# Hybrid decoder step on one core: first top-k and its gathers ahead of the sample rows' second normalisation

## The chip, the cores and the metric

The kernel runs on 1 core of one Trainium2 chip. The metric is the time of one launch in device microseconds (us). Engines are named as the profile names them: PE (TensorE), DVE (VectorE), ACT (ScalarE), POOL (GpSimd), SP (SyncE). SPq and POOLq are the instructions by which SP and POOL issue DMAs.

## The reference

One inference step of a one-layer decoder over 256 prompt rows and 8 sample rows: adaLN modulation, a mixer (block-sparse attention over a paged cache beside an mLSTM), a residual with a layer norm, and then a PEER expert mixer. The change lies between the first layer norm and PEER:

```
x  = layer_norm(ALPHA * x + g1 * (mixed @ w_out), ln1_g, ln1_b)
h2 = standardize(x) * (1.0 + sc2) + sh2
f  = peer(h2, w_query, sub_keys, expert_u, expert_v)
x  = layer_norm(ALPHA * x + g2 * f, ln2_g, ln2_b)

def peer_rows(h, w_query, sub_keys, expert_u, expert_v):
    qry = (h @ w_query).reshape(R, 8, 2, 128)
    half = einsum('rpsd,snd->rpsn', qry, sub_keys)
    half_s, half_i = top_k(half, 16)                      # for each head and half
    cand_s = half_s[:, :, 0, :, None] + half_s[:, :, 1, None, :]
    cand_i = half_i[:, :, 0, :, None] * 128 + half_i[:, :, 1, None, :]
    best_s, best_j = top_k(cand_s, 16)                    # 16 experts for each row and head
    idx = take_along_axis(cand_i, best_j)
    act = gelu(einsum('rd,rpkd->rpk', h, expert_u[idx]))
    return einsum('rpk,rpkd->rd', softmax(best_s) * act, expert_v[idx])
```

Rows are independent of each other. Every row needs 8 x 16 rows of 4 KB of `expert_u` and as many of `expert_v`, 16,384 rows long each.

## The kernel before

Rows are handled in three tiles: t = 0 and t = 1 are 128 prompt rows each, t = 2 is the 8 sample rows. All is in program order, written out for each engine, with semaphores between engines; no scheduler moves anything.

**The PEER stage** is cut into 17 units: units 0 to 7 are the eight heads of tile 0, units 8 to 15 those of tile 1, and unit 16 holds the sample rows (8 rows x 8 heads x 16 experts, in 8 steps). A step k of unit n is one gather of `expert_u` (`gather_u(n, k)`) and one of `expert_v` (`gather_v(n, k)`), each 128 rows of 4 KB (512 KB) by an indirect DMA that POOL issues in `gather` (line 536). DVE multiplies a u row block with h2 and sums (`dots`, line 1773, one instruction for each step), turns the 16 sums into weights (`weights_of`), ACT builds a diagonal matrix from each weight (line 1320), and PE multiplies it with the v block and accumulates (`accumulate`, line 578, four records for each step).

**The slots.** There are 8 slots for u blocks and 8 for v blocks, in the four 16 KB blocks of the tile `ring`. The u slots lie where the two blocks of `w_out` were; they are free before this stage. Slots 0 to 3 of v lie in the block of the first part of `w_query` (`BQ`), slots 4 to 7 in that of the second (`BQ + 1`). PE frees them by adding 4 to `v_slot_free` (line 1000) after it has computed queries 0 to 3 for tiles 1 and 2, and again after queries 4 to 7. `gather_v(0, j)` waits for `v_slot_free` of j + 1. A u slot that is used again waits for `u_slot_free`, which the `dots` instruction that read it gives.

**The way there.** DVE runs `norm2(t)` for each tile (lines 1682 to 1695): residual, layer norm, standardisation and modulation to h2. Each `norm2` needs a reciprocal root twice, which POOL computes (`rsqrt(t)`, line 481, twice for each tile, waiting for `var_ready`). For t = 2 it reads modulation rows that SP loads from DRAM (`mods`) into `mod` (line 457, semaphore `ln1_in`), in the place that tile 1's rows had, so SP waits for `h2_ready` of 2. PE transposes h2 of a tile (`h2_T(t)`, line 586 by record) and multiplies it with `w_query`: first queries 0 to 3 of tile 0 alone, which yield the scores of unit 0 (`scores(0)`, two products into bank 0), then `h2_T(1)`, `scores(1)`, then it waits for `h2_T(2)`, and only then computes queries 0 to 7 for the rest of the rows (`queries`). DVE's `topk(n, part)` has 11 parts (lines 1715 to 1751) and ends with the indices of unit n (`idx_ready`). Units 0 and 1 have theirs before `dots(0)`; later ones lie between the steps of `dots`.

After `h2_ready` of 3 SP loads the third part of `w_query` (2 MB) and three vectors of 512 KB each (lines 460 to 463), 3.67 MB in all.

The order around the change was, on DVE: `norm2(0)`, `norm2(1)`, `norm2(2)`, a memset, `topk(0)`, `topk(1)`, `dots(0)`. On POOL: six `rsqrt`, then `gather_u(0, 0..15)`, then for each step one u gather of the next unit and one v gather of this unit.

## Time and profile before

| | us |
|---|---|
| median of 3 runs | 1151.73 |
| lowest, highest | 1148.32, 1151.9 |
| the profiled execution | 1152.14 |
| its span in the profile | 1150.3 |

| busy in the span | us | share |
|---|---|---|
| PE | 904.8 | 79% |
| DVE | 746.6 | 65% |
| POOL | 625.5 | 54% |
| ACT | 193.4 | 17% |

The span has three stretches: mixer and projections up to some 380 us, the passage with the two norms from there to about 434 us, and the gathers up to about 1120 us. The clock that PE was granted was 0.93 of full speed on average.

### The profile page before, as it was taken

Reading aid. Unit: us, or ns where it says so; the run is one execution under the profiler, and the core shown is the slowest. Engines: PE = TensorE matmul, PEld = TensorE weight load, DVE = VectorE, ACT = ScalarE, POOL = GpSimd, SP = SyncE. Lnnn points to the kernel's source line nnn. Section 1 sums busy time; section 2 is a strip of 40 time slices with the busy share of each in tenths; the row PEclk is TensorE's granted clock in tenths of the full one; section 3 lists DMA queues with packets and bytes.
Section 4 is the critical chain, followed back from the end, with each engine's and each line's share of the span. In section 5 each row is a group of like instructions: output and inputs, shape, how many; then the busy total and the mean of one; then the engine's idle time right before and its main releaser. Section 6 shows DMA issues by size and latency. Waiting matters only on the chain.

```text
span 1150.3 us, 10322 instructions
## 1 busy us (share of the span) xinstructions
PE 904.8 (79%) x2919; PEld 406.0 (35%) x2919; DVE 746.6 (65%) x1645; ACT 193.4 (17%) x575; POOL 625.5 (54%) x605
## 2 busy tenths in 40 slices
PE   2899993567779966899888877778777777777795
PEld 0565642124333355444334322223222222222231
DVE  2277888333526889766666766766886676676635
ACT  0111111371010021211110211111121021021012
POOL 0045557721000006777767677777677677777760
PEclk8799995688779988799899999999999999999998
DMA  9979999668999629999999999999999999999992
GB/s 327 380 259 378 386 392 346 226 252 276 305 356 364 234 76 373 409 409 408 406 409 409 409 409 409 410 408 409 409 411 409 409 409 409 409 409 402 409 361 80
DMA packets 141294, 413.02 MB, mean 359 GB/s; under 512 B 14731, under 2 KB 21648, under 8 KB 138132
## 3 DMA queue, kind: packets, MB, share of 16 engines
q0 software_dynamic: 76608, 278.97, 61.3%
q1 hardware_dynamic: 49524, 109.91, 26.5%
q10 hardware_dynamic: 15106, 23.49, 5.8%
q8 instruction: 24, 0.39, 0.1%
q14 instruction: 32, 0.26, 0.1%
HBM read 406.00 MB, written 6.37 MB: 359 GB/s over the span
## 4 chain that ended last, share of the span: by engine, by line
DMA 35%; POOL 20%; PE 16%; DVE 12%; issue 9%; SPq 6%; ACT 2%; ACTq 0%; DVEq 0%; PEldq 0%; POOLq 0%
POOL ring L536 19%; DMA ring<-in_expert_v,idx 15%; DMA ring<-in_expert_u,idx 8%; PE bank L578 8%; PE bank L575 7%; DMA ring<-in_cache_k 6%; DMA ring<-in_w_ada 4%; SPq L426 4%; DVE ring L1773 2%; SPq L421 2%; DVE ra L1424 1%; DMA ring<-in_cache_v 1%; PE bank L586 1%; DVE small L1689 1%; PE bank L582 1%
## 5 line engine op out<-in xcount | busy, mean ns | idle before, releaser
L578 PE MATMUL bank<-ring,mix 128*128 128x512 f32 (+1 forms) x1056 | 513.9, 619 | 117.6 <-DMA ring<-in_expert_v,idx 108.0
L1773 DVE CUSTOM_DVE_ANT_0 ring<-ring,bank 128x1024 f32<-128x1024 f32 x256 | 311.5, 1220 | 177.2 <-DMA ring<-in_expert_u,idx 176.3
L578 PEld LDWEIGHTS bank<-ring,mix 128*128 128x128 f32 (+1 forms) x1056 | 183.0, 188 | 436.1 <-DMA ring<-in_expert_v,idx 271.8
L536 POOL DMA_INDIRECT ring<-in_expert_u,idx x264 | 250.2, 948 | 110.8 <-issue 69.2
L536 POOL DMA_INDIRECT ring<-in_expert_v,idx x264 | 251.4, 952 | 89.2 <-issue 59.8
L1320 ACT ACTIVATE mix<-cst,small 128x128 f32<-128x128 f32 (+1 forms) x264 | 92.2, 392 | 254.1 <-PE bank L578 232.7
L493 POOL TENSOR_TENSOR ra<-ra 128x1024 f32<-128x1024 f32 x32 | 75.0, 2345 | 88.8 <-DVE ra L1424 88.8
L481 POOL TENSOR_TENSOR small<-small 128x1 f32<-128x1 f32 (+1 forms) x9 | 6.0, 672 | 174.8 <-DVE small L1692 148.5
L575 PE MATMUL bank<-ht,ring 128*128 128x264 f32 (+2 forms) x448 | 93.0, 371 | 5.0 <-DVE w L1414 2.6
L1424 DVE TENSOR_TENSOR ra<-ring,bank 128x2048 f32<-128x2048 f32 x32 | 73.1, 2287 | 36.2 <-PE bank L575 19.6
L575 PEld LDWEIGHTS bank<-ht,ring 128*128 128x128 f32 x448 | 79.0, 200 | 18.9 <-issue 5.4
L575 PE MATMUL bank<-ring,ht 128*128 128x512 f32 (+1 forms) x240 | 82.5, 601 | 2.6 <-ACT ht L1245 1.5
L575 PE MATMUL bank<-ring,small 128*9 128x512 f32 x192 | 36.0, 891 | 31.9 <-DMA ring<-in_w_ada 31.7
L575 PEld LDWEIGHTS bank<-ring,ht 128*128 128x128 f32 (+1 forms) x240 | 32.3, 164 | 48.4 <-issue 46.9
L578 PE MATMUL bank<-ring,lt 128*8 128x512 f32 x256 | 37.0, 695 | 8.8 <-DMA ring<-in_cache_v 6.3
L1312 ACT ACTIVATE small<-small 128x16 f32<-128x16 f32 (+1 forms) x17 | 3.7, 216 | 222.3 <-DVE small L1788 222.3
L1436 DVE TENSOR_REDUCE w<-ra 128x32 f32<-128x1024 f32 x32 | 38.9, 1214 | 2.6 <-POOL ra L493 1.5
L575 PE MATMUL bank<-ht,mod 128*128 128x264 f32 x128 | 29.8, 386 | 0.0
L575 PEld LDWEIGHTS bank<-ht,mod 128*128 128x128 f32 x128 | 24.3, 190 | 7.5 <-issue 3.8
L1116 ACT ACTIVATE r<-bank 128x264 f32<-128x264 f32 (+1 forms) x22 | 9.9, 448 | 98.3 <-PE bank L575 98.3
L575 PEld LDWEIGHTS bank<-ring,small 128*9 128x9 f32 x192 | 5.2, 109 | 55.3 <-DMA ring<-in_w_ada 33.7
L1773 DVE DVE_READ_ACCUMULATOR2_ANT small<- 128x1 f32 x264 | 21.8, 83 | 0.0
(313 smaller groups left out, 713.7 us busy)
## 6 DMA issues: line engine op xcount, KB each, us to landing
ring<-in_cache_k SPq DMA_DIRECT2D x128, 256.0 KB, 8.4
ring<-in_cache_v SPq DMA_DIRECT2D x128, 256.0 KB, 4.1
ring<-in_w_ada SPq DMA_DIRECT2D x10, 2048.0 KB, 10.7
ring<-in_w_in ACTq DMA_DIRECT2D x5, 2048.0 KB, 14.8
ring<-in_expert_u,idx POOLq DMA_INDIRECT x264, 13.2
ring<-in_expert_v,idx POOLq DMA_INDIRECT x264, 13.3
ring<-in_w_in SPq DMA_DIRECT2D x2, 2048.0 KB, 20.7
ring<-in_w_ada ACTq DMA_DIRECT2D x2, 2048.0 KB, 10.6
```

The costliest lines, as they stand in the source:

```text
L421: pages = [q.value_load(ptab[0:1, e:e + 1]) for e in entries]
L426: q.dma_start(ring_t[:, 8192 + at:8192 + at + N], rows[bass.ds(page, 1), :, :].rearrange("g r n -> (g r) n")).then_inc(sems(f"kv{x % 4}"), 16)
L493: E.op(g.tensor_tensor(part[:, :, 0:AD // 2], part[:, :, 0:AD // 2], part[:, :, AD // 2:], ALU.add), "kp_folded")
L536: nc.gpsimd.indirect_dma_start(ring_t[:, col(g_in):col(g_in) + DM], None, table, bass.IndirectOffsetOnAxis(tok[:, n * PK + k:n * PK + k + ...
L575: return nc.tensor.matmul(out, lhsT, rhs, start=start, stop=stop)
L578: return nc.tensor.matmul(out, lhsT, rhs, start=False, stop=False, skip_group_check=True)
L582: return nc.tensor.matmul(out, zeros[:, 0:rows], zeros, start=True, stop=False, skip_group_check=True)
L586: return nc.tensor.transpose(out, in_, cst[0:rows, C_EYE:C_EYE + rows])
L1320: E.op(a.activation(MIX[:, (at_v % DR) * P:(at_v % DR) * P + out_rows], src, ACT.Copy, scale=wG[par][:, k:k + 1]), "diag_w")
L1424: E.op(v.tensor_tensor(KP[x % 2].rearrange("p (g n) -> p g n", g=4), pages, bank[4 + b % 2][:].unsqueeze(1).broadcast_to([P, 4, AW]), ALU. ...
L1436: E.op(v.tensor_reduce(LK[b % 2][:, x % 4 * 32:(x % 4 + 1) * 32], KP[x % 2].rearrange("p (x d) -> p x d", d=AD)[:, :, 0:AD // 2], AX, ALU. ...
L1773: E.op(v.tensor_tensor_reduce(out=u, in0=u, in1=h2, scale=1.0, scalar=0.0, op0=ALU.mult, op1=ALU.add, accum_out=w[:, k:k + 1]), "u_slot_free")
```

## The change

DVE runs the 11 parts of `topk(0)` between `norm2(1)` and `norm2(2)`; `topk(1)` stays behind `norm2(2)` and the memset. POOL runs the two `rsqrt(2)` after the eighth gather of unit 0 instead of ahead of the first, and puts `gather_v(0, 0..3)` behind them, ahead of `gather_u(0, 8..15)`. SP loads the sample's modulation rows in two parts: the first third (g1) after `var_ready` of 6, which is the first variance of tile 1, and the rest after `h2_ready` of 2 as before. ACT computes the exponentials of unit 0 (`best(0)`) ahead of the sample's h2 transpose copy (`h2T_out(2)`) and not behind it. PE's program is the same.

```diff
             for j in range(2):
                 weights(BQ + j, w_q, j)
+            q.wait_ge(sems("var_ready"), 6)
+            load(MOD[0:NB, 2 * DM:3 * DM], mods[0:NB, 2 * DM:3 * DM], "ln1_in")
             q.wait_ge(sems("h2_ready"), 2)
-            load(MOD[0:NB, 2 * DM:5 * DM], mods[0:NB, 2 * DM:5 * DM], "ln1_in")
+            load(MOD[0:NB, 3 * DM:5 * DM], mods[0:NB, 3 * DM:5 * DM], "ln1_in")
...
-            for t in range(3):
+            for t in range(2):
                 rsqrt(t)
                 rsqrt(t)
...
             for k in range(PK):
                 gather_u(0, k)
+                if k == UR - 1:
+                    rsqrt(2)
+                    rsqrt(2)
+                    for j in range(UR // 2):
+                        gather_v(0, j)
...
-                    gather_v(n, k)
+                    if n or k >= UR // 2:
+                        gather_v(n, k)
...
             h2_to_bank(0)
+            best(0)
             h2T_out(2)
-            best(0)
...
-            q.wait_ge(sems("ln1_in"), 96)
+            for part in range(TOPK_PARTS):
+                topk(0, part)
+            q.wait_ge(sems("ln1_in"), 112)
             norm2(2)
             E.op(v.memset(MIX[0:NB, 2048:2560], 0.0), "zeros_ready")
-            for n in range(2):
-                for part in range(TOPK_PARTS):
-                    topk(n, part)
+            for part in range(TOPK_PARTS):
+                topk(1, part)
```

The instruction order of POOL around its first gathers, before. `small` is the reciprocal root, `ring` a slot:

```order
L481 TENSOR_TENSOR small<-small 128x1 [waits var_ready] x4
L481 TENSOR_TENSOR small<-small 8x1 [waits var_ready] x2
L536 DMA ring<-in_expert_u,idx 128x1024 [waits idx_ready,blocks_used]
L536 DMA ring<-in_expert_u,idx 128x1024 x3
L536 DMA ring<-in_expert_u,idx 128x1024 [waits blocks_used]
L536 DMA ring<-in_expert_u,idx 128x1024 x3
L536 DMA ring<-in_expert_u,idx 128x1024 [waits u_slot_free] x8
L536 DMA ring<-in_expert_u,idx 128x1024 [waits u_slot_free,idx_ready]
L536 DMA ring<-in_expert_v,idx 128x1024 [waits v_slot_free]
```

The same place of POOL's program in the changed kernel, whose lines stand two further down:

```order
L483 TENSOR_TENSOR small<-small 128x1 [waits var_ready] x4
L538 DMA ring<-in_expert_u,idx 128x1024 [waits idx_ready,blocks_used]
L538 DMA ring<-in_expert_u,idx 128x1024 x3
L538 DMA ring<-in_expert_u,idx 128x1024 [waits blocks_used]
L538 DMA ring<-in_expert_u,idx 128x1024 x3
L483 TENSOR_TENSOR small<-small 8x1 [waits var_ready] x2
L538 DMA ring<-in_expert_v,idx 128x1024 [waits v_slot_free] x4
L538 DMA ring<-in_expert_u,idx 128x1024 [waits u_slot_free] x8
L538 DMA ring<-in_expert_u,idx 128x1024 [waits u_slot_free,idx_ready]
L538 DMA ring<-in_expert_u,idx 128x1024 [waits u_slot_free] x4
L538 DMA ring<-in_expert_v,idx 128x1024 [waits v_slot_free]
```

The two roots of 8 rows now stand behind eight gathers, and four v gathers stand between the eighth and the ninth u gather.

The order of DVE from the end of `norm2(1)` to the first part of `topk(0)`, before:

```order
L1695 SCALAR_TENSOR_TENSOR r<-mix,small,mod 128x1024 [waits rstd_ready,dve_steps]
L1682 TENSOR_TENSOR mix<-bank,mod 8x512 [waits ln1_in,y_mm,h2_ready]
L1682 TENSOR_TENSOR mix<-bank,mod 8x512
L1684 SCALAR_TENSOR_TENSOR mix<-x,mix 8x1024 [waits dve_steps]
...
L1695 SCALAR_TENSOR_TENSOR r<-mix,small,mod 8x1024 [waits rstd_ready,dve_steps]
L1844 MEMSET mix 8x512 [waits h2_ready]
L1715 MAX small<-bank 128x8 [waits scores]
```

The same place of DVE's program in the changed kernel, up to the start and the end of `norm2(2)`; its lines stand eight to ten further down:

```order
L1703 SCALAR_TENSOR_TENSOR r<-mix,small,mod 128x1024 [waits rstd_ready,dve_steps]
L1723 MAX small<-bank 128x8 [waits scores,y_mm,h2_ready]
...
L1759 SCALAR_TENSOR_TENSOR idx<-small 128x16 [waits dve_steps]
L1690 TENSOR_TENSOR mix<-bank,mod 8x512 [waits y_mm,ln1_in]
...
L1703 SCALAR_TENSOR_TENSOR r<-mix,small,mod 8x1024 [waits rstd_ready,dve_steps]
L1854 MEMSET mix 8x512 [waits h2_ready]
L1723 MAX small<-bank 128x8 [waits scores]
```

`topk(0)` has moved ahead of the 15 instructions of `norm2(2)`, whose last one gives `h2_ready` to PE and to SP.

## Rows read from the trace of the kernel before

**Rows 1.** The page, 40 slices of 28.8 us: GB/s moved by the DMA engines.
```profile
GB/s 327 380 259 378 386 392 346 226 252 276 305 356 364 234 76 373 409 409 408 406 409 409 409 409 409 410 408 409 409 411 409 409 409 409 409 409 402 409 361 80
```
**Rows 2.** Busy time by stretch; columns in the first line, DMA share and GB/s last.
```profile
core 0: us, PE busy (x) PEld busy (x) DVE busy (x) ACT busy (x) POOL busy (x), PEclk, DMA share, GB/s
409.40:424.40 15.00, 7.15 (x64) 6.88 (x63) 10.88 (x17) 3.22 (x8) 1.07 (x2) 0.91 0.02 7
424.40:434.20 9.80, 9.43 (x69) 9.33 (x70) 9.32 (x41) 1.81 (x13) 0.00 (x0) 0.79 0.92 322
455.00:480.00 25.00, 16.18 (x29) 7.02 (x30) 20.79 (x60) 4.67 (x14) 18.90 (x21) 0.64 1.03 409
560.00:1100.00 540.00, 431.43 (x956) 164.75 (x955) 375.83 (x980) 87.52 (x268) 391.50 (x413) 1.00 1.03 408
```
**Rows 3.** The DMA view, 424 to 464 us: q0 carries gathers, q1 SP's loads.
```profile
DMA packets 4398, 14.38 MB, mean 359 GB/s; under 512 B 380, under 2 KB 380, under 8 KB 4396
q0 software_dynamic: 2924, 10.68, 69.8%
q1 hardware_dynamic: 1472, 3.67, 25.7%
```
**Rows 4.** DVE's timeline: start us, us, line, operation, [idle before <-releaser].
```profile
408.13 1.28 DVE L1695 SCALAR_TENSOR_TENSOR r<-mix,small,mod 128x1024 f32<-128x1024 f32 x1
413.00 1.28 DVE L1682 TENSOR_TENSOR mix<-bank,mod 8x512 f32<-8x512 f32 x2 [3.58 <-DMA mod<-mods]
418.61 1.27 DVE L1695 SCALAR_TENSOR_TENSOR x<-mix,small,ra 8x1024 f32<-8x1024 f32 x1
422.96 1.27 DVE L1695 SCALAR_TENSOR_TENSOR r<-mix,small,mod 8x1024 f32<-8x1024 f32 x1
...
424.81 0.41 DVE L1715 MAX8 small<-bank 128x8 f32<-128x128 f32 x2
433.15 0.18 DVE L1751 SCALAR_TENSOR_TENSOR idx<-small 128x16 uint32<-128x16 f32 x1
439.48 0.69 DVE L1744 TENSOR_TENSOR w<-cst,small 128x512 f32<-128x512 f32 x1
441.78 1.22 DVE L1773 CUSTOM_DVE_ANT_0 ring<-ring,bank 128x1024 f32<-128x1024 f32 x1
...
459.63 1.22 DVE L1773 CUSTOM_DVE_ANT_0 ring<-ring,bank 128x1024 f32<-128x1024 f32 x1
463.14 0.19 DVE L1803 TENSOR_TENSOR small<-small 128x16 f32<-128x16 f32 x1
```
**Rows 5.** POOL's timeline: the roots of line 481 and the gathers of line 536.
```profile
390.51 1.67 POOL L481 TENSOR_TENSOR small<-small 128x1 f32<-128x1 f32 x1 [121.23 <-DVE small L1692]
421.68 0.54 POOL L481 TENSOR_TENSOR small<-small 8x1 f32<-8x1 f32 x1 [3.82 <-DVE small L1692]
434.21 1.06 POOL L536 DMA_INDIRECT ring<-in_expert_u,idx  x1 [12.00 <-DVE idx L1751]
439.32 0.94 POOL L536 DMA_INDIRECT ring<-in_expert_u,idx  x1 [0.30 <-issue]
440.56 1.15 POOL L536 DMA_INDIRECT ring<-in_expert_u,idx  x1 [0.31 <-issue]
443.25 0.94 POOL L536 DMA_INDIRECT ring<-in_expert_u,idx  x1 [0.30 <-issue]
455.68 0.94 POOL L536 DMA_INDIRECT ring<-in_expert_v,idx  x1 [0.30 <-issue]
```
**Rows 6.** PE's timeline, and one row of ACT's that waits for the first accumulation.
```profile
414.47 0.61 PE L575 MATMUL bank<-lt,r 128*128 128x128 f32 x4
...
425.75 9.05 PE L575 MATMUL bank<-ht,ring 128*128 128x136 f32 x64 [0.37 <-ACT ht L1256]
...
463.82 3.77 PE L582 MATMUL bank<-mix 8*128 8x512 f32 x4 [12.96 <-ACT mix L1320]
471.35 0.40 ACT L1320 ACTIVATE mix<-cst,small 128x128 f32<-128x128 f32 x1 [5.53 <-PE bank L578]
```

## The prediction

> **What bounds the kernel now.** I read the page's slices first. From slice 16 on the DMA engines move 402 to 411 GB/s up to slice 37 [rows 1], and the table by stretch says 408 GB/s with a DMA share of 1.03 over the 540 us from 560 to 1100 us, where PE is busy 431 us, DVE 376 and POOL 392 [rows 2]. No engine is full there; the transfers are. The stage must move 528 gathers of 0.524 MB, which at 409 GB/s are 1.28 us each and 677 us in all. So what the end of the kernel depends on is when this stream starts and whether it is broken, and a gather that is moved before the stream starts is worth 1.28 us.
>
> Next I looked for where the engines of the DMA stand still. In slice 14 they move 76 GB/s [rows 1], and from 409.4 to 424.4 us just 7 GB/s [rows 2]. DVE's timeline shows why: `norm2(1)` ends at 409.4, DVE waits 3.58 us for the sample's modulation rows, runs `norm2(2)` from 413.00 to 424.23, and `topk(0)` from 424.81 to 433.33 [rows 4]. POOL waits for these indices and issues its first gather at 434.21 [rows 5]. Between 424.4 and 434.2 the DMA engines are busy with SP's 3.67 MB, which `h2_ready` of the third tile lets go [rows 2, 3]. After 434.2 POOL issues a gather every 1.24 us (0.94 and a gap of 0.30), or 1.26 on average from 434.21 to 455.68, which are 17 steps [rows 5].
>
> **What comes earlier.** `topk(0)` needs `scores(0)`, which PE computes at 414.47 and has done at 415.08 [rows 6]. PE's work up to there doesn't depend on `norm2(2)`, so it doesn't move. DVE is free at 409.4 and waits some 5.8 us, then `topk(0)` runs from about 415.25 and takes 8.52 us (424.81 to 433.33), to 423.8. The distance from its end to the first gather was 434.21 - 433.33 = 0.88. The first gather is issued at about 424.65, **9.56 us earlier**. The two loads of modulation rows cost nothing: the first now starts while `norm2(1)` is still under way and the second at 409.4, where the one of before started, which had landed at 413.0 [rows 4], 11 us before `norm2(2)` now wants it. The 9.56 us are what the change gives.
>
> **What comes later.** Here POOL's order decides. Eight u gathers need 434.21 to 443.25 and 0.94 more, 9.98 us [rows 5], so the eighth is out at 434.63. Only then POOL computes the root that `norm2(2)` wants.
> - DVE starts `norm2(2)` at 423.8 and is ready for the root 5.6 us later (413.00 to 418.61, [rows 4]), at 429.4. With a gap of 0.3 and a root of 0.54 [rows 5] it comes at 435.5. DVE stands for 6 us. The other row of such a root, 1.67 us after a long pause [rows 5], is the upper bound: 436.6. I take 0.54, since POOL has been at work, and keep 1.1 us for the range.
> - From the write of x to the end of h2 it was 418.61 to 424.23, 5.62 us. `h2_ready` of 3 comes at 441.2, **17 us later** than before (424.23).
> - PE's `h2_T(2)`, queries 0 to 3 and the release of v slots 0 to 3 follow. Before, the queries ended at 425.75 + 9.05 = 434.80, which is 10.57 us after `h2_ready` [rows 6]. Now they end at 441.2 + 10.57 = 451.8.
> - POOL reaches `gather_v(0, 0)` after its second root, at about 439, and stands there for 13 us until 452.0. Behind it in its queue stand the u gathers 8 to 15. They couldn't go much earlier anyway: their slots are freed by `dots(0)`, which DVE starts after the memset and `topk(1)`. Before, this was 441.78 - 424.23 = 17.55 us after `h2_ready` [rows 4], so now it is at 458.7 less the 8.4 us of `topk(0)` that are no longer in it (433.24 to 424.81 before), that is 450.3. Both waits end within 2 us of each other.
>
> So the stream of gathers starts in earnest at 452.0, where it started at 434.2. That is 17.8 us later, with 8 gathers (4.19 MB, 10.25 us at 409 GB/s) already in. **Deficit: 17.8 - 10.25 = 7.55 us.** SP's 3.67 MB are moved in both kernels ahead of the stream: before at 424 to 435, now from 441.2 for 9 us, to 451.5. The engines of the DMA are idle from about 438 to 442 and from 451 to 454. The count in bytes is the same: before, 14.38 MB are moved from 424 to 464 us [rows 3] and 17.8 us more at 409 GB/s [rows 2] make 21.66 MB by 481.8 us. Now by 481.8 it is 4.19 + 3.67 + 10.68 MB (what gathers moved in 29.8 us after the first one, [rows 3]) = 18.54 MB. 3.12 MB at 409 GB/s are 7.6 us.
>
> **What may add to it.** First, PE's clock. PE was idle for the 7.85 us that its 7.15 us of work leave of the 15 before 424.4, and had a mean clock of 0.79 in that stretch [rows 2], so some 4 us at its lower level of 1.2 GHz. Now it is idle from 416.6 to 441.3. In 455 to 480 us, with an idle time of 13 us before [rows 6], the mean was 0.64 [rows 2], and PE's first accumulation ended at 471.35, 7.5 us after 463.82, where four such matmuls and four zeroing ones take about 4 at full clock. Bounds for v slots 0 to 3: 0 and 2.4 us; I take 0.4, since the dense queries are the same instructions that brought the clock up before.
>
> Second, the v slots' second use. Unit 0's weights come 3.7 us after its last `dots` starts (459.63 to 463.33, [rows 4]), and the first accumulation ends 8.0 us after that (471.35, [rows 6]). Now u gather 15 is issued at 452.0 + 11 x 1.24 = 465.7, lands some 6.5 us later (before, the 16th was issued at 434.21 + 15 x 1.26 = 453.1 and its `dots` started at 459.63), and its `dots` starts at 472.2; the weights are there at 475.9 and slot 0 of v is free at 483.9. `gather_v(0, 8)` is in turn at 452.0 + 25 x 1.24 = 483.1. Before it was 455.68 + 16 x 1.24 = 475.5 against 471.35, a slack of 4.2 us. This slack is gone, and POOL may wait 0 to 3 us; transfers under way cover the first of it. I take 0.5.
>
> Sum: 7.55 + 0.4 + 0.5 = 8.45, and on the profiled execution 1152.14 + 8.45 = 1160.6. The median lies 0.41 below that execution, so **1160.2 us**.
>
> A further row bears on the first eight gathers. Gathers beside `topk` took 0.94 us, also the one of 439.32 beside line 1744, which reads two operands from SBUF; two took 1.06 and 1.15 [rows 4, 5]. The Trainium skill, "GPSIMD Engine Reference", section "Key points", says that GpSimd shares its SBUF interfaces with VectorE and that they contend with DVE instructions that have two SBUF inputs. `norm2(2)` is made of such. By that rule each gather would take up to 1.15 instead of 0.94, 8 x 0.2 = 1.7 us, and the time would be 1161.9. The row at 439.32 speaks against it.
>
> **Rivals.**
> - *The head start passes through.* The stream begins 9.56 us earlier and isn't broken: 1151.7 - 9.6 = **1142.2 us**. It needs v slots 0 to 3 free when POOL has its eighth gather out, 434.6, and `dots(0)` under way by then. For: idle DMA engines from 409 to 424 are there to be used. Against: PE frees the slots only after `h2_ready` of 3, which cannot be before 434.2 + 10. Partial forms (DVE's root computed while gathers are under way) end at 1148 to 1151. Chance 0.05.
> - *The deficit is made up.* POOL issues every 1.24 us and the stream drains every 1.28, so POOL could be ahead. If the stream could go at 413 GB/s when more is outstanding, 1% of 677 us would be 6.8 us, and the time 1151.7 to 1155. Against: 22 slices between 402 and 411 GB/s [rows 1] in which POOL was ahead all the time. Chance 0.12.
> - *POOL's waits for v slots become a chain.* If PE works at its lower clock from 476 us on, with two late queries between its accumulations in the unit (a query of 136 columns took 9.05 / 4 = 2.3 us, so one of 264 some 4.4, [rows 6]), slots come later than POOL wants them for all of unit 0. One such query more costs 4.4, so 3 to 6 us more, **1163 to 1167 us**. It decides from a first accumulation that ends after 485. Chance 0.15.
>
> **How the numbers follow.** The forecast case (POOL blocked from 439 to 452, little else) has the remaining 0.68, with 1157 to 1163 as its own range: 7.55 less 2 for the two waits that end within 2 us of each other, up to 7.55 + 1.1 + 2.4, on 1151.7. For 8 in 10 I reach half into the third case on one side and into the second on the other: 1154.5 to 1165.5. A measurement of this kernel can tell about 0.3% (3.5 us) from no change. Faster by more: 0.05. Within: most of the second rival, 0.10. Slower by more: 0.85.
>
> **What the profile after would show.** First gather at 424 to 425 us; eight gathers, then DVE's line 1703 waiting some 6 us for POOL; `h2_ready` work of PE (8-row transposes) at 441 instead of 424; the fifth to eighth gaps of POOL small and one of 12 to 14 us ahead of the first v gather, ended by PE; two dips of DMA at 438 to 442 and 451 to 454; from there 409 GB/s as before. I'm wrong if the v gathers' wait is short, if the ninth gather is issued before 448, or if the rate in the stream differs from 409 by more than 2.

## The result and the profile after

| | before | after |
|---|---|---|
| median, us | 1148.53 (10 runs) | 1157.71 (10 runs) |
| lowest to highest | 1143.66 to 1152.04 | 1155.71 to 1161.15 |
| profiled execution | 1152.14 | 1158.43 |
| span in the profile | 1150.3 | 1156.6 |

The changed kernel is slower: the ratio is 1.0081, with a 95% interval from 1.0064 to 1.0099, or 9.2 us on the medians (7.4 to 11.4 by the interval). The forecast was 8.45 us more. As a time it was 1160.2 us, on a median of 1151.73 of three runs; over ten runs the median before is 3.2 us lower, and 1157.71 lies in the forecast range of 1154.5 to 1165.5.

The two traces don't start the passage of the norms at the same time. In the kernel before, `norm2(1)` ends at 409.41 us [rows 4], and in the changed one at 406.77, though no work ahead of it was taken out. Over all kernels below this point lies between 401.3 and 410.4 us, which is the spread of the mixer stage from one execution to the next. So I call it **E**, and give times behind it as distances from E. From E to the end of the span it is 740.9 us before and 749.8 after: **8.9 us more**, which agrees with the medians.

DVE's timeline of the changed kernel answers to [rows 4]:

```profile
405.49 1.28 DVE L1703 SCALAR_TENSOR_TENSOR r<-mix,small,mod 128x1024 f32<-128x1024 f32 x1
412.58 0.50 DVE L1723 MAX8 small<-bank 128x8 f32<-128x128 f32 x2 [5.80 <-PE bank L583]
421.00 0.18 DVE L1759 SCALAR_TENSOR_TENSOR idx<-small 128x16 uint32<-128x16 f32 x1
425.36 1.27 DVE L1701 SCALAR_TENSOR_TENSOR mix<-mix,small,ra 8x1024 f32<-8x1024 f32 x1
433.11 1.27 DVE L1703 SCALAR_TENSOR_TENSOR x<-mix,small,ra 8x1024 f32<-8x1024 f32 x1 [6.49 <-POOL small L483]
437.46 1.27 DVE L1703 SCALAR_TENSOR_TENSOR r<-mix,small,mod 8x1024 f32<-8x1024 f32 x1
462.33 1.22 DVE L1781 CUSTOM_DVE_ANT_0 ring<-ring,bank 128x1024 f32<-128x1024 f32 x1 [5.33 <-DMA ring<-in_expert_u,idx]
```

`topk(0)` starts on PE's scores, 5.80 us after `norm2(1)`, and its last row starts at 421.00. Then `norm2(2)` runs, and at its first root DVE stands for 6.49 us. The last row of `norm2(2)`, which lets PE go, comes at 437.46 (E + 30.7), where it came at 422.96 (E + 13.6) before. The last row of the fence shows what this does to the dot products: the ninth waits 5.33 us for its u block.

POOL's timeline answers to [rows 5]:

```profile
422.06 1.06 POOL L538 DMA_INDIRECT ring<-in_expert_u,idx  x1 [17.32 <-DVE idx L1759]
425.99 1.46 POOL L538 DMA_INDIRECT ring<-in_expert_u,idx  x1 [0.30 <-issue]
431.48 0.94 POOL L538 DMA_INDIRECT ring<-in_expert_u,idx  x1 [0.31 <-issue]
432.44 0.56 POOL L483 TENSOR_TENSOR small<-small 8x1 f32<-8x1 f32 x1
436.18 0.55 POOL L483 TENSOR_TENSOR small<-small 8x1 f32<-8x1 f32 x1 [3.18 <-DVE small L1700]
451.49 1.00 POOL L538 DMA_INDIRECT ring<-in_expert_v,idx  x1 [14.76 <-PEq L1008]
483.29 0.94 POOL L538 DMA_INDIRECT ring<-in_expert_v,idx  x1 [0.98 <-PE bank L586]
```

The root stands right behind the eighth gather, at 432.44. Behind the second root POOL waits 14.76 us for PE to free the first v slot. Only then the stream goes on.

PE's timeline answers to [rows 6]:

```profile
438.88 0.99 PE L594 MATMUL bank<-cst,r 8*128 8x8 f32 x8 [24.98 <-DVE r L1703]
440.25 10.71 PE L583 MATMUL bank<-ht,ring 128*128 128x136 f32 x64 [0.37 <-ACT ht L1264]
475.52 3.78 PE L590 MATMUL bank<-mix 8*128 8x512 f32 x4 [8.50 <-ACT mix L1328]
```

PE stood for 24.98 us ahead of the sample's transposes, and the 64 products of queries 0 to 3 then took 10.71 us, against 9.05 before.

The table of busy time by stretch, with the clock PE was granted, the DMA share and GB/s last, answers to [rows 2]:

```profile
409.40:424.40 15.00, 4.50 (x40) 4.20 (x38) 11.31 (x39) 3.16 (x8) 2.04 (x2) 0.83 0.05 6
424.40:438.00 13.60, 0.00 (x0) 0.00 (x0) 6.84 (x11) 0.00 (x0) 7.29 (x9) 0.50 0.82 302
438.00:442.00 4.00, 2.74 (x16) 2.68 (x17) 3.74 (x18) 0.28 (x2) 0.00 (x0) 0.50 0.43 122
442.00:452.00 10.00, 9.55 (x61) 9.31 (x61) 9.66 (x26) 1.66 (x12) 0.51 (x1) 0.78 0.82 318
452.00:456.00 4.00, 4.00 (x20) 3.42 (x19) 4.00 (x9) 0.52 (x3) 3.08 (x4) 1.00 0.66 198
560.00:1100.00 540.00, 431.13 (x947) 165.86 (x948) 376.46 (x988) 85.70 (x263) 393.16 (x415) 0.98 1.03 409
```

The first eight gathers are issued from E + 15.3 on and move at 302 GB/s from E + 17.6 to E + 31.2 (424.40 to 438.00). That is not the stretch in which the DMA engines stood idle before, which is E to E + 15 [rows 2]. The same distances from E in the kernel before:

```profile
427.04:440.64 13.60, 13.15 (x84) 12.21 (x84) 12.88 (x54) 2.47 (x17) 4.91 (x6) 0.94 0.96 346
```

There the engines moved SP's loads and then the first gathers, at 346 GB/s. So the eight early gathers took the place of SP's loads, which now come later: from E to E + 31.2 us the DMA view shows 4.27 MB in the changed kernel and 5.10 MB before. Then there are two dips, at 438 to 442 and at 452 to 456 us. From 560 to 1100 us the rate is 409 GB/s, against 408 before. The stream itself is the same; what differs is what it has moved by then. From E to E + 80 us the DMA view shows 24.88 MB before and 20.92 MB after, and 3.96 MB at 409 GB/s are 9.7 us.

### The profile page after: what moved, and what is told of

It reads as the page before. It is cut to its first block, busy times and chain, and to the rows that moved or that the text cites. A ratio compares the mean times of both kernels' runs of the same rounds, so it can differ in the third digit from the quotient of the medians.

```text
span 1156.6 us, 10323 instructions
## 1 busy us (share of the span) xinstructions
PE 904.9 (78%) x2919; PEld 410.0 (35%) x2919; DVE 745.3 (64%) x1645; ACT 193.3 (17%) x575; POOL 627.0 (54%) x605
## 3 DMA queue, kind: packets, MB, share of 16 engines
q0 software_dynamic: 76608, 278.97, 61.1%
## 4 chain that ended last, share of the span: by engine, by line
DMA 35%; PE 20%; POOL 19%; issue 9%; DVE 8%; SPq 7%; ACT 2%; ACTq 0%; DVEq 0%; PEldq 0%; POOLq 0%
POOL ring L538 18%; DMA ring<-in_expert_v,idx 15%; PE bank L586 9%; PE bank L583 9%; DMA ring<-in_expert_u,idx 8%; DMA ring<-in_cache_k 6%; SPq L426 4%; DMA ring<-in_w_ada 4%; SPq L421 2%; DVE ra L1432 1%; DVE ring L1781 1%; PE bank L594 1%; DMA ring<-in_cache_v 1%; PE bank L590 0%; SPq L390 0%
## 5 line engine op out<-in xcount | busy, mean ns | idle before, releaser
L583 PE MATMUL bank<-ring,small 128*9 128x512 f32 x192 | 36.5, 898 | 31.5 <-DMA ring<-in_w_ada 31.3
L594 PE MATMUL bank<-cst,r 128*128 128x128 f32 (+3 forms) x72 | 10.2, 290 | 26.6 <-DVE r L1703 25.0
L583 PEld LDWEIGHTS bank<-ring,small 128*9 128x9 f32 x192 | 5.1, 108 | 54.2 <-DMA ring<-in_w_ada 33.0
## 6 DMA issues: line engine op xcount, KB each, us to landing
ring<-in_w_ada ACTq DMA_DIRECT2D x2, 2048.0 KB, 10.7
```

The costliest lines, as they stand in the source:

```text
L583: return nc.tensor.matmul(out, lhsT, rhs, start=start, stop=stop)
L594: return nc.tensor.transpose(out, in_, cst[0:rows, C_EYE:C_EYE + rows])
```

## The experiments

**Theory.** The end of the kernel is set by one stream of transfers: every byte, SP's loads included, that is moved early behind E is won at 409 GB/s, and every hole is lost. **Rivals:** that the stream makes up for a late start; that PE's clock or the v slots are what was lost; and that it is the turn at which gathers are issued which counts, not bytes.

All kernels are set against the kernel before on the same chip. "MB" is what was moved from E to E + 80 us, and the last column is the difference to before divided by 409 GB/s. Times are us.

| kernel | ratio, 95% interval | E to end | against before | 1st gather | 9th | 30th | MB | from MB |
|---|---|---|---|---|---|---|---|---|
| before | | 740.9 | | E+24.8 | E+35.1 | E+61.2 | 24.88 | |
| after | 1.0081, 1.0064 to 1.0099 | 749.8 | +8.9 | 15.3 | 44.7 | 70.9 | 20.92 | +9.7 |
| v_back | 1.0071, 1.0050 to 1.0091 | 747.8 | +6.9 | 15.3 | 42.5 | 68.7 | 21.74 | +7.7 |
| roots_early | 1.0046, 1.0025 to 1.0066 | 744.2 | +3.3 | 15.3 | 38.8 | 65.0 | 23.31 | +3.8 |
| hold_u8 | 1.0063, 1.0042 to 1.0084 | 746.9 | +6.0 | 24.5 | 41.7 | 67.7 | 22.22 | +6.5 |
| split_own | 0.9979, 0.9962 to 0.9995 | 737.2 | -3.7 | 21.2 | 31.5 | 57.6 | 26.20 | -3.2 |
| warm | 1.0072, 1.0049 to 1.0095 | 748.6 | +7.7 | 15.3 | 43.0 | 69.1 | 21.58 | +8.1 |
| roots_first | 1.0054, 1.0034 to 1.0073 | 747.8 | +6.9 | 23.8 | 36.1 | 67.4 | 21.84 | +7.4 |
| halves | 1.0013, 0.9995 to 1.0031 | 741.4 | +0.5 | 16.4 | 27.8 | 59.8 | 24.47 | +1.0 |
| early_loads | 0.9967, 0.9950 to 0.9984 | 737.0 | -3.9 | 21.2 | 31.6 | 57.7 | 26.33 | -3.5 |
| early_both | 0.9967, 0.9949 to 0.9985 | 736.0 | -4.9 | 16.4 | 27.8 | 57.7 | 26.43 | -3.8 |
| whole_loads | 0.9997, 0.9980 to 1.0014 | 740.6 | -0.3 | 16.4 | 27.8 | 61.1 | 24.63 | +0.6 |
| all_early | 0.9939, 0.9922 to 0.9957 | 733.3 | -7.6 | 16.4 | 27.8 | 54.2 | 26.54 | -4.1 |

"30th" is the issue of the 30th gather, u and v together. From it to the span's end it is 678.3 to 680.5 us in all kernels but one (halves, 681.6). Each row of times is of one profiled execution, the ratio is of all runs.

### A hole by itself: hold_u8

In the kernel before, POOL's ninth gather is held until the eighth `dots` has freed its slot. Nothing else is changed.

```diff
             for k in range(PK):
+                if k == UR:
+                    q.wait_ge(sems("u_slot_free"), UR)
                 gather_u(0, k)
```

> The kernel before with one wait added: POOL issues the ninth u gather only when the eighth dots is over (451.0 us) instead of the first (it was issued at 444.5), a hole of 6.5 us in the stream right behind eight gathers. Theory (the stream is bound by the transfers, and a hole at its start is never made up): 4.5 to 6.5 us above the kernel before, the lower end if transfers under way cover 2 us. Rival (POOL issues faster than the transfers drain, and the stream makes up a hole): 0 to 1.5 us above.

POOL's timeline shows the hole:

```profile
448.13 0.94 POOL L536 DMA_INDIRECT ring<-in_expert_u,idx  x1 [7.08 <-DVE small L1775]
```

And the busy time of the hole, with PE's clock third from last:

```profile
441.00:448.10 7.10, 6.42 (x30) 5.09 (x28) 6.87 (x14) 1.32 (x8) 0.06 (x1) 1.00 0.60 230
```

The hole cost 7.08 less the usual gap of 0.30, that is 6.8 us of POOL's turn. PE was at 1.00 of its clock, the v slots were free in time, and `norm2(2)` was where it was. From E to the end it was 6.0 us more, in the 4.5 to 6.5 that had been expected, and on the medians 7.0 (1154.83 against 1147.87), a little above. So a hole in the stream costs about its own length and is not made up in the 680 us behind it. That refutes the second rival of the prediction.

### Which part of the change: v_back and roots_early

v_back is the changed kernel with the four v gathers back in their old places:

```diff
                     rsqrt(2)
                     rsqrt(2)
-                    for j in range(UR // 2):
-                        gather_v(0, j)
...
-                    if n or k >= UR // 2:
-                        gather_v(n, k)
+                    gather_v(n, k)
```

> The changed kernel with one part undone: the four v gathers go back to their places behind the sixteenth u gather, so the ninth u gather stands right behind the two roots in POOL's queue. In the changed kernel POOL waited 14.76 us ahead of the first v gather, until 451.49. Theory (the stream can't start again before the sample's h2 is ready, by either road): the ninth u gather now waits for the first dots, which was over at 449.0, so the stream starts again 2.4 us earlier and the time is 6 to 7.5 us above the kernel before instead of 9.2. Rival (the block of v gathers at the head of POOL's queue is the cost, and without it the stream would go on): at most 2 us above the kernel before.

```profile
446.29 1.00 POOL L538 DMA_INDIRECT ring<-in_expert_u,idx  x1 [12.57 <-DVE small L1778]
```

This is POOL's row. The wait for a v slot is gone, and one of 12.57 us for the first `dots` stands in its place. The ninth gather comes at E+42.5 where it came at E+44.7, and from E to the end it is 6.9 us more than before, where 6 to 7.5 had been expected. So by these two traces the v block is worth at most 2.0 to 2.2 us of the 8.9; the intervals of the two ratios overlap. (1.4 us of it is the clock in the one trace of the changed kernel, as shown under warm.) The rest lies in the wait for `norm2(2)`, on which both waits depend.

roots_early is the changed kernel with the roots behind the fourth and the seventh gather:

```diff
-                if k == UR - 1:
-                    rsqrt(2)
-                    rsqrt(2)
+                if k in (3, 6):
+                    rsqrt(2)
+                if k == UR - 1:
```

> The changed kernel with POOL computing the sample's two roots behind its fourth and its seventh gather instead of both behind the eighth. Theory: DVE's wait of 6.49 us for the first root shrinks to about 1.5, h2_ready of the sample comes 5 us earlier (433.7 instead of 438.7), PE frees the v slots 5 us earlier, and the time falls by 5, to 4 us above the kernel before. Rival (the cost is the order of top-k and normalisation on DVE and its 8.5 us alone, the root is hidden beside gathers): no change from the changed kernel, 8 to 10 us above the kernel before.

DVE's timeline, with the two waits for a root:

```profile
428.94 1.32 DVE L1703 SCALAR_TENSOR_TENSOR x<-mix,small,ra 8x1024 f32<-8x1024 f32 x1 [1.51 <-POOL small L483]
433.82 1.33 DVE L1703 SCALAR_TENSOR_TENSOR r<-mix,small,mod 8x1024 f32<-8x1024 f32 x1 [0.54 <-POOL small L483]
```

POOL's timeline, the wait behind the eighth gather:

```profile
446.33 0.94 POOL L538 DMA_INDIRECT ring<-in_expert_v,idx  x1 [11.44 <-PEq L1008]
```

DVE's wait fell from 6.49 us to 1.51 and 0.54. The sample's h2 comes 4.4 us earlier, the first v gather 5.95 us earlier (E+38.8 against E+44.7), and from E to the end it is 5.6 us less (5 had been expected). The ratio falls from 1.0081 to 1.0046, or by 4.0 us. So the roots behind eight gathers cost some 4 us, the largest single part of the loss that one edit takes away. That the v gather won 1.6 us more than h2 is PE's products, which took 9.15 us instead of 10.71; what that says of the order is taken up with the next experiment.

### PE's clock by itself: warm

The changed kernel with 100 matmuls added between `scores(1)` and `h2_T(2)` that nobody reads:

```diff
             E.wait("h2T_out")
+            for _ in range(100):
+                mm(bank[4][:, 0:P], SKT[:, 0:P], SKT[:, 0:P])
             h2_T(2)
```

> The changed kernel with 100 products of 128 x 128 x 128 that nobody reads, which PE computes while it would wait for the sample's h2, so that its granted clock is at the upper level when the queries begin. In the changed kernel these four queries were over 12.5 us after h2_ready, in the kernel before 10.6. Theory (the lower clock is the 2 us by which the restart of the gathers came later than I had worked out): 9 us after h2_ready, the first v gather 3.5 us earlier, and the time 5 to 6.5 us above the kernel before. Rival (the ninth u gather waits for the first dots anyway, so the clock is covered): 8.5 to 9.5 us above, as the changed kernel.

Busy time by stretch:

```profile
430.00:437.00 7.00, 6.92 (x62) 6.73 (x61) 4.06 (x6) 0.00 (x0) 2.91 (x4) 1.00 0.88 325
440.00:443.30 3.30, 3.30 (x17) 3.30 (x16) 3.16 (x18) 0.08 (x1) 0.00 (x0) 0.50 0.95 330
443.30:452.00 8.70, 8.22 (x60) 7.69 (x60) 8.43 (x19) 1.58 (x12) 1.96 (x3) 1.00 0.85 306
```

And PE's timeline:

```profile
438.48 0.66 PE L594 MATMUL bank<-cst,r 8*128 8x8 f32 x8 [1.56 <-DVE r L1705]
439.51 9.35 PE L583 MATMUL bank<-ht,ring 128*128 128x136 f32 x64 [0.38 <-ACT ht L1266]
```

The clock was 2.4 GHz (1.00) until 437, as meant. PE then waited 1.56 us, ran eight short transposes, and was granted 1.2 GHz (0.50) from 440 to 443.3, though it was busy in that stretch all the time. So the lower clock was not avoided: the products took 9.35 us, the first v gather came 1.8 us earlier, and the end 1.2 us. The expectation (5 to 6.5 us above the kernel before) was missed; on the medians it is 8.9 us above, where the rival had put it.

The other traces say more. Here are PE's rows in v_back, where PE waited exactly as long as in the changed kernel, and in split_own, described below, where it waited 4.30 us:

```profile
435.88 0.99 PE L591 MATMUL bank<-cst,r 8*128 8x8 f32 x8 [24.98 <-DVE r L1700]
437.25 9.34 PE L580 MATMUL bank<-ht,ring 128*128 128x136 f32 x64 [0.37 <-ACT ht L1261]
...
420.62 10.55 PE L577 MATMUL bank<-ht,ring 128*128 128x136 f32 x64 [0.38 <-ACT ht L1258]
```

The same 64 products took 9.34 us after a wait of 24.98, and 10.55 after one of 4.30; early_loads has 9.26 us after 4.29. Over all 13 traces they took 9.05 to 10.71 us, and these four show that the time doesn't follow PE's wait. So the 10.71 us of the changed kernel's trace belong to that execution; that its order causes them isn't shown. The clock accounts for 1.7 us of that one trace at most, and isn't the cause of the rest.

### SP's early part by itself: split_own

The kernel before, with the g1 rows loaded after the first variance of tile 1, as the change does, and under a semaphore of their own; the later half of `norm2(2)` waits for the rest.

```diff
+            q.wait_ge(sems("var_ready"), 6)
+            load(MOD[0:NB, 2 * DM:3 * DM], mods[0:NB, 2 * DM:3 * DM], "g1_in")
             q.wait_ge(sems("h2_ready"), 2)
-            load(MOD[0:NB, 2 * DM:5 * DM], mods[0:NB, 2 * DM:5 * DM], "ln1_in")
+            load(MOD[0:NB, 3 * DM:5 * DM], mods[0:NB, 3 * DM:5 * DM], "ln1_in")
```

> The kernel before with only the read-back in two parts, on two semaphores: the sample's normalisation starts when g1 is there, which is when tile 1's is over, and waits for the rest only at its second scaling. Order of DVE and POOL as before. Theory: the wait of 3.58 us for the modulation rows goes, everything from there on comes 3.5 us earlier, the stream of gathers too, and the time falls by 3.5 us, to 0.997 of the kernel before. Rival (something else is ready only then, PE's transposes or SP's loads): 0 to 1 us less.

DVE's timeline, the end of `norm2(1)` and the start of `norm2(2)`:

```profile
406.74 1.28 DVE L1699 SCALAR_TENSOR_TENSOR r<-mix,small,mod 128x1024 f32<-128x1024 f32 x1
408.06 1.28 DVE L1684 TENSOR_TENSOR mix<-bank,mod 8x512 f32<-8x512 f32 x2
```

The 3.58 us between these two rows [rows 4] are gone, all behind them moves by 3.6 us, and the end by 3.7 (3.5 had been expected). The ratio is 0.9979, which is 2.4 us with an interval from 0.6 to 4.4. This is the one part of the change that helps, and the change couldn't use it: with `topk(0)` in between, DVE no longer waited there for these rows.

### Bytes or turns: roots_first and halves

roots_first is the changed kernel, with its order of DVE (`topk(0)` ahead of `norm2(2)`), but POOL computes both roots ahead of its first gather, and the v gathers stand where they stood before.

```diff
-            for t in range(2):
+            for t in range(3):
                 rsqrt(t)
                 rsqrt(t)
...
-                if k == UR - 1:
-                    rsqrt(2)
-                    rsqrt(2)
-                    for j in range(UR // 2):
-                        gather_v(0, j)
```

> The order on DVE alone: the first top-k ahead of the sample's normalisation as in the changed kernel, but POOL computes both roots of the sample ahead of its first gather, and the v gathers stand where they stood in the kernel before. So no engine waits for POOL, and the first gather is issued 23.5 us after tile 1's normalisation ends (24.8 in the kernel before), the ninth at about 36 (35.1 before). What moves late is h2_ready of the sample (25.6 after that end instead of 14.8) and with it SP's 3.67 MB, which the kernel before moves ahead of the gathers and this one at the same time with them. Theory in bytes (loads and gathers are one stream, and its first byte counts): 5 to 7 us above the kernel before. Theory in issues (what counts is when POOL issues its gathers): 0 to 1.5 us above.

Now `h2_ready` of 3, which lets SP's 3.67 MB go, and the first gather fall together. The DMA view of E to E + 55 us of the kernel before, with the number of DMAs, KB each and the median us to landing last:

```profile
mod<-in_w_query SPq DMA_DIRECT2D x1, 2048.0 KB, 8.6
ring<-in_expert_u,idx POOLq DMA_INDIRECT x21, 6.3
```

The same view of roots_first:

```profile
mod<-in_w_query SPq DMA_DIRECT2D x1, 2048.0 KB, 14.9
ring<-in_expert_u,idx POOLq DMA_INDIRECT x18, 11.2
```

One of POOL's waits in roots_first:

```profile
451.31 0.94 POOL L538 DMA_INDIRECT ring<-in_expert_u,idx  x1 [1.62 <-DVE small L1775]
```

The first gather comes 1.0 us earlier than before (E+23.8 against E+24.8), the ninth 1.0 us later (E+36.1 against E+35.1), and yet the kernel is 6.9 us slower, at the upper end of the 5 to 7 us expected by bytes. The 2 MB load takes 14.9 us instead of 8.6 and the gathers 11.2 instead of 6.3, while the DMA engines move some 400 GB/s in all, as before. The gathers' late landing holds `dots(0)`, and POOL waits for u slots of 1.3 to 2.2 us, five times. The loads had been moved in a time in which no gather was to be had; now 0.07 MB are moved from E to E + 24.8 us, against 3.26 before, and the loads take the gathers' share later. This also shows that the parts of the loss don't add up: here DVE waits for no root and no v gather blocks POOL, and three quarters of the 8.9 us are still lost.

halves cuts `norm2(2)`: its first half and first root ahead of `topk(0)`, the second half behind it, its root behind the first gather. The v gathers stand behind the 16 u gathers, and the parts of `topk(1)` between the `dots` of unit 0. It has split_own's loads.

```diff
                     E.op(v.scalar_tensor_tensor(dst, y, rstd[sl, t:t + 1], shift, ALU.mult, ALU.add), name)
                     E.sync()
+                    if between and not name:
+                        between()
...
-            norm2(2)
+            norm2(2, first)
...
-                    if 0 < n < LAST and k < TOPK_PARTS:
+                    if n < LAST and k < TOPK_PARTS:
```

> Modulation rows on two semaphores, the first top-k between the halves of the sample's normalisation, second root behind the first gather, second top-k between the first unit's dots, four v gathers behind the sixteenth u gather, as in early_both; but all 3.67 MB of SP's loads wait for the sample's h2 as in the kernel before, so that they run beside the first gathers. No engine waits for POOL. From the end of tile 1's normalisation the first gather is at 16.4 us and h2_ready at 20. Theory in bytes: the stream of loads and gathers begins at 18.3 us, where the kernel before begins its loads at 16.6, so the two are level within 2 us: 0.998 to 1.002 of the kernel before, with the thirtieth gather issued at 60 to 62 us as in the kernel before (61.2). Theory in issues (8 us earlier first gather passes through): 6 to 8 us below.

DVE's timeline, the longest wait for a u block:

```profile
433.38 1.22 DVE L1785 CUSTOM_DVE_ANT_0 ring<-ring,bank 128x1024 f32<-128x1024 f32 x1 [2.96 <-DMA ring<-in_expert_u,idx]
```

POOL's timeline, the longest of its waits for a u slot:

```profile
446.45 0.94 POOL L539 DMA_INDIRECT ring<-in_expert_u,idx  x1 [1.61 <-DVE small L1785]
```

The first gather comes 8.4 us earlier than before, the ninth 7.3, and the end 0.5 us **later**. Whoever counted the turns of the first gathers would have expected 7 to 8 us of gain. In bytes there is none: loads and gathers overlap, a gather takes 10.7 us to land, DVE waits up to 2.96 us for one, and POOL up to 1.61 us for a slot, time and again. By E + 80 us 24.47 MB are moved against 24.88. The theory of bytes stands, the one of the first turns falls. The turn of a late gather, such as the 30th, is another matter: it tells the end nearly as well as the bytes do (here 1.4 us early, and the end 0.5 us late), since by then the bytes have held back the turns.

### The loads out of the gathers' way: early_loads, early_both, whole_loads, all_early

If it is the bytes, SP's 3.67 MB belong into the idle DMA engines ahead of the first gather. Some of their places in SBUF are in use by the sample rows until late. early_loads takes split_own and cuts the loads by partitions, so that only partitions 0 to 31 wait for `h2_ready` of 3; early_both is the same on the order of halves.

```diff
+            load(WQ_LATE[32:P, :].rearrange("p (k n) -> p k n", k=KT), w_q[32:P, :, 2 * N:3 * N], "wq_in")
+            load(RA[32:P, 2 * DM:3 * DM], mods[NB:NB + 1, 5 * DM:6 * DM].partition_broadcast(P - 32), "ln2_in")
+            load(RA[:, 0:DM], A["ln2_g"].partition_broadcast(P), "ln2_in")
+            load(RA[:, DM:2 * DM], A["ln2_b"].partition_broadcast(P), "ln2_in")
             q.wait_ge(sems("h2_ready"), 3)
+            load(WQ_LATE[0:32, :].rearrange("p (k n) -> p k n", k=KT), w_q[0:32, :, 2 * N:3 * N], "wq_in")
+            load(RA[0:32, 2 * DM:3 * DM], mods[NB:NB + 1, 5 * DM:6 * DM].partition_broadcast(32), "ln2_in")
```

> The kernel before with the sample's modulation rows on two semaphores (as in split_own) and with 2.9 of SP's 3.67 MB moved ahead: the two ln2 vectors whole, and partitions 32 to 127 of the third part of w_query and of g2, are loaded as soon as tile 1's h2 is ready, when the DMA engines are idle, and only partitions 0 to 31 wait for the sample's h2. Theory in bytes: 2.9 MB less in the stream, of which the part that was moved while no gather was out gains nothing: before the first gather is issued the loads are over in both kernels, so the gain over split_own is the dip at the first gathers alone, 0 to 1.5 us; 3.5 to 5 us below the kernel before. If the whole 2.9 MB counted it would be 7 us more, 10 below.

> A version meant to beat both. The loads as in early_loads; DVE runs the first half of the sample's normalisation in the time in which it waits for the first scores, then the first top-k, then the second half; POOL computes the first root ahead of the gathers and the second behind the first gather; the second top-k lies between the steps of the first unit's dots, as in later units; the four v gathers stand behind the sixteenth u gather and ahead of the next unit's. By my reckoning, from the end of tile 1's normalisation: first gather at 16.3 us (24.8 in the kernel before), no hole of more than 2 us behind it, 19.9 MB moved by 60 us where the kernel before has 16.6. Theory in bytes: 6 to 8 us below the kernel before. If only the sequence of POOL's issues counted, 7 to 8.5 below; if the second use of the v slots holds the stream, 2 to 4 below.

early_loads gives 3.9 us, just 0.2 more than split_own, in the 3.5 to 5 us that had been expected. early_both gives 4.9 us from E, and 6 to 8 had been expected; by their ratios, both 0.9967, the two can't be told apart. DVE's timeline of early_both, one of its waits:

```profile
435.69 1.22 DVE L1787 CUSTOM_DVE_ANT_0 ring<-ring,bank 128x1024 f32<-128x1024 f32 x1 [2.50 <-DMA ring<-in_expert_u,idx]
```

The DMA view of early_both from 406.5 to 424 us, slices of 0.44 us, with the busy tenths and GB/s:

```profile
DMA  0573799999999999999999999999921000000000
GB/s 0 150 70 61 248 309 239 234 220 272 229 197 201 211 257 253 206 211 215 229 286 300 290 262 253 328 403 403 375 112 28 9 0 0 0 0 0 0 0 0
```

The DMA engines were busy nine tenths of the time and yet moved some 200 to 300 GB/s for most of it, and 400 only at the end. Whole loads were that slow in one place alone: in whole_loads the two ln2 vectors began at 184 to 328 GB/s for some 2 us, and these vectors are under way here too. So the cut is likely to be what makes the loads slow, but that isn't shown: no run has one such load alone. And the last two loads, of 32 partitions, still ran beside the first gathers, where DVE waited 2.5 us twice.

whole_loads therefore cuts the third part of `w_query` by columns (0.5 MB early, 1.5 MB after `h2_ready` of 3) and puts `topk(1)` as a block behind the eighth `dots`.

```diff
+            load(WQ_LATE[:, 0:DM].rearrange("p (k n) -> p k n", k=2), w_q[:, 0:2, 2 * N:3 * N], "wq_in")
             q.wait_ge(sems("h2_ready"), 3)
+            load(WQ_LATE[:, DM:4 * DM].rearrange("p (k n) -> p k n", k=KT - 2), w_q[:, 2:KT, 2 * N:3 * N], "wq_in")
```

> As early_both, with two edits: no load is cut by partitions (the two ln2 vectors and two of the eight column blocks of the third part of w_query, 1.5 of 3.67 MB, are loaded as soon as tile 1's h2 is ready, the rest after the sample's h2), and the whole second top-k stands behind the eighth of the first unit's dots. Expected from the end of tile 1's normalisation: first gather 16.4 us; dots in step with the landings instead of the holes of 2.5 us that early_both showed; thirtieth gather at 55 to 57 (57.7 in early_both and in early_loads). Theory (the span ends 679.3 us after the thirtieth gather is issued, whatever comes before it): 4 to 6 us below the kernel before, 1 to 3 below early_both. Rival (the v slots' second use holds the stream from the thirty-fourth gather on): as early_both.

POOL's timeline, the wait for a u slot behind `topk(1)`:

```profile
460.38 0.94 POOL L540 DMA_INDIRECT ring<-in_expert_u,idx  x1 [4.02 <-DVE small L1786]
```

The DMA view from E to E + 55 us:

```profile
mod<-in_w_query SPq DMA_DIRECT2D x1, 1536.0 KB, 11.7
ring<-in_expert_u,idx POOLq DMA_INDIRECT x21, 9.4
```

It gained nothing (0.3 us from E), where 4 to 6 us had been expected. 2 MB still went beside the first gathers (11.7 us for the load, 9.4 for a gather), and behind the block of `topk(1)` POOL waited 4.02 us for a u slot. Two things were changed at once here, so the share of each isn't known.

all_early puts the sample's scale and shift rows into a place that is free (`SN`), so that none of SP's loads has to wait for the end of `norm2(2)`: all are whole and are issued on tile 1's and the sample's first results. The order is that of halves, and the diff is against halves: the two kernels differ in nothing but these loads and the place of these rows.

```diff
-            q.wait_ge(sems("h2_ready"), 2)
-            load(MOD[0:NB, 3 * DM:5 * DM], mods[0:NB, 3 * DM:5 * DM], "ln1_in")
-            q.wait_ge(sems("h2_ready"), 3)
+            load(SN[0:NB, 512:2560], mods[0:NB, 3 * DM:5 * DM], "ln1_in")
             q.wait_ge(sems("cs_stored"), 32)
-            load(WQ_LATE.rearrange("p (k n) -> p k n", k=KT), w_q[:, :, 2 * N:3 * N], "wq_in")
             load(RA[:, 0:DM], A["ln2_g"].partition_broadcast(P), "ln2_in")
             load(RA[:, DM:2 * DM], A["ln2_b"].partition_broadcast(P), "ln2_in")
+            q.wait_ge(sems("var_ready"), 8)
+            load(WQ_LATE.rearrange("p (k n) -> p k n", k=KT), w_q[:, :, 2 * N:3 * N], "wq_in")
+            q.wait_ge(sems("var_ready"), 9)
```

> The changed kernel with the sample roots ahead of the first eight gathers, the sample normalisation's first half ahead of the first top-k, the second top-k's parts between the dot blocks of sample 0 (as in halves), and now all of SyncE's late loads (3.67 MB: sample scale/shift rows, third part of w_query in one piece, expert gate rows, ln2_g and ln2_b) issued whole, on tile 1's results and not on h2's, so that they are over about when the first gather starts. E is the end of tile 1's normalisation, 409.41 in the trace of before. One stream (bytes): by E+60 some 20 MB have moved against 16.7 before, no load is left to share with the gathers, landings are near 6.3 us again and not 7 to 12, the first gather issues at E+16.4, the 30th at E+54 to E+56, so that from E to the span's end there are 733.5 to 735.5 us against 740.9 before: ratio 0.993 to 0.9955. Rival, the turn of the u slots by the dot products and the top-k parts between them holds the stream and not the bytes: the 30th gather is at E+57 to E+58 as in early_both, 736 to 737 us from E, ratio 0.996 to 0.997. If loads and gathers that run together slow one another more than their bytes, the first gathers land in 9 us or more and nothing is gained on before.

POOL's timeline, the first gather and the root behind it:

```profile
423.47 1.06 POOL L539 DMA_INDIRECT ring<-in_expert_u,idx  x1 [11.53 <-DVE idx L1764]
424.56 1.36 POOL L483 TENSOR_TENSOR small<-small 8x1 f32<-8x1 f32 x1
```

DVE's timeline, the first `dots`:

```profile
429.84 1.22 DVE L1786 CUSTOM_DVE_ANT_0 ring<-ring,bank 128x1024 f32<-128x1024 f32 x1 [1.84 <-DMA ring<-in_expert_u,idx]
```

The DMA view: GB/s from 407 to 430 us in slices of 0.575 us, and the landings in the 55 us from E:

```profile
GB/s 0 0 0 0 0 0 0 0 0 71 61 292 367 410 399 402 420 410 381 346 103 0 0 0 0 0 0 0 0 0 0 64 114 242 335 427 413 371 399 378
...
mod<-in_w_query SPq DMA_DIRECT2D x1, 2048.0 KB, 8.1
ring<-in_expert_u,idx POOLq DMA_INDIRECT x23, 7.3
```

The 2 MB move at 346 to 420 GB/s, whole again, and are over 4 us ahead of the first gather. (One vector of 0.5 MB waits for the sample's second variance, which DVE computes behind `topk(0)`, and is issued at 424.21, beside the first gathers. I had expected it to be over by then; a gather lands in 7.3 us and not in 6.3.) DVE's first `dots` has to wait for data and not the other way, and from 427 to 470 us no gap of POOL's is over 0.36 us. The 30th gather is at E+54.2 where it was at E+61.2, and from E to the end there are 733.3 us, 7.6 less than before and 8.1 less than in halves; 733.5 to 735.5 had been expected. So with the order as it is in halves, moving SP's loads out of the gathers' way is worth 8.1 us, and the early first gather pays only together with it. The ratio is 0.9939, with an interval from 0.9922 to 0.9957: some 7 us less than the kernel before, and it is faster than both the kernel before and the changed one. Its interval lies below all others' but those of early_loads and early_both, with which it overlaps a little; from E it is 2.7 us better than early_both. Its row in the table shows 4.1 us from MB, not 7.6, because 1.1 MB of SP's loads lay ahead of E. Counted from E - 6.8 us, 27.70 MB are moved against 24.89 before, 6.9 us.

## Why the prediction was right

The measured 9.2 us stand against 8.45 forecast, and the mechanism is the one forecast: POOL's order holds `norm2(2)`, this holds the restart of the gathers, and the stream makes nothing up. The steps of the forecast, with 2.64 us added to the times of the changed trace, to stand on the E of the one before:

| step | forecast | measured, +2.64 |
|---|---|---|
| first gather | 424.65 | 422.06, 424.70 |
| eighth gather out | 434.63 | 432.42, 435.06 |
| DVE's wait for the root | 6 | 6.49 |
| `h2_ready` of 3 | 441.2 | 438.73, 441.37 |
| first v gather | 452.0 | 451.49, 454.13 |
| POOL's wait at the v slot's second use | 0 to 3, taken 0.5 | 0.98 - 0.30 = 0.68 |
| rate from 560 to 1100 us | 409 | 409 |

- **The deficit** (later restart less eight gathers) held: 454.13 - 434.21 - 10.25 = 9.7 us measured, of which 7.55 were forecast under this name. The end moved 8.9. The 0.8 us between them lie within the 2.2 us by which kernels differ from the 30th gather to the end, and I can't say more of them.
- **The sum came closer than its terms, and that is luck.** The restart came 2.1 us later than forecast for the deficit, most of it by a clock that another execution may not show, and from the 30th gather to the end the changed kernel then took 0.7 us less than the one before. The term of 0.5 us for the v slots' second use isn't seen in the end: POOL's 0.68 us lie behind the 30th gather, in that shorter part. The interval of the ratio spans 4 us, so no run tells terms of this size apart on the medians.
- **PE's clock was 1.3 us off in this trace.** It was taken at 0.4 us, with bounds of 0 and 2.4. The argument for the low value was that the queries are the same instructions which had brought the clock up before. In this trace they brought it up later: in the changed kernel the granted clock is 0.50 from 438.8 to 446.4, and 1.00 from 446.8 to 451; before, it was 0.50 from 424.4 to 428.4 and 0.99 after that. 3.6 us more at half the speed are 1.8 us, and the queries' end moved by 1.66 (10.71 against 9.05 us). The first v gather came 2.13 us later than forecast: 0.17 from `h2_ready`, 1.66 from the clock, and 0.3 between the queries' end and the gather. But v_back, with the same wait of 24.98 us, took 9.34 us, 0.3 more than before, which is the forecast value; split_own took 10.55 after a wait of only 4.30. So 0.4 us isn't shown to be wrong for the order, and the 1.7 us aren't shown to be its price.
- **That both waits end within 2 us** of each other was shown by v_back: without the v gathers the ninth gather comes 2.2 us earlier (forecast 1.7), and the end 2.0; with the 9.34 us of v_back in the place of 10.71 it would be 0.8.
- **The head start didn't pass through** since `norm2(2)` was held behind it. halves shows that this wasn't the only thing in its way: with the first gather 8.4 us early and POOL never blocked for long, nothing was won as long as SP's loads went beside it. The prediction counted these bytes in its total, but didn't see that a stream that starts early meets them: it argued for this rival by the idle DMA engines from 409 to 424 us, while the early gathers, from E + 15.3 on, could only take the place of SP's loads. The 9.6 us that it gave for the full head start were reached by no kernel; all_early, which moves the loads too, has 7.6.
- **The stream makes nothing up**: hold_u8. The rival with chance 0.12 falls.
- **POOL's waits for v slots didn't become a chain**: behind 483.29 POOL's gaps were 0.30 us again up to 495 us, though the first accumulation ended at 483.05, which is 485.7 with the 2.64 added and so just past the 485 that the prediction had named as the sign of a chain.

On the first eight gathers, which the prediction weighed by themselves: they took 10.36 us from the first start to the last end, against 9.98 before, so 0.38 us more. One of them took 1.46 us, beside DVE's line 1701 of 425.36, which reads two operands from SBUF; the same happened in roots_early, and in all_early a root beside such a row took 1.36 us instead of 0.54. Gathers beside `dots`, which reads one operand from SBUF and one from PSUM, took 0.94. Not every such row slows a gather: the first one, beside the row of line 1692 (`mix<-x,mix`), took 1.06, as it did before beside `topk`. In kind this agrees with the rule that the prediction weighed (the Trainium skill, "GPSIMD Engine Reference", "Key points"), but the eight lost 0.38 us, a quarter of the 1.7 us that the prediction had worked out for it.

## What to carry to other kernels

Where the profile shows hundreds of microseconds at one steady DMA rate, count the bytes moved by a fixed time, all queues together: here they gave the time from E to the end of all thirteen kernels to within 1.2 us, once the early bytes of all_early were counted from the same point. The count sums up what has been lost so far; why it was lost is read from the waits. A head start for one engine is worth nothing if an instruction on which the stream's next slots depend is queued behind it, or if it meets other loads that were free where they stood. So first move the loads into the idle time, then start the stream earlier. Before you count a head start as a gain, look at what the DMA engines moved at that same distance from the common event: here it was SP's loads.
